# Expert loop: rows turned by VectorE in 32x32 blocks, gate/up products of both visits ahead of both down products

### What is the reference?

```python
def expert_block(args):
    xblk, e = args
    hid = jax.nn.silu(xblk @ w_gate[e]) * (xblk @ w_up[e])
    return hid @ w_down[e]

yb = lax.map(expert_block, (xb, block_e)).reshape(rows, d)
out = jnp.zeros((n_tok + 1, d), t.dtype).at[slot_tok].add(yb * slot_gate[:, None].astype(yb.dtype))
```

### What was edited?

The rows are turned by VectorE straight from the gathered rows in SBUF to `xT`, in 32x32 blocks: 16 instructions of 32 partitions x 256 elements for the long visit and 8 for the short one. TensorE's transposes of rows, the PSUM tile that they wrote and VectorE's copies are gone. TensorE now makes the gate/up products of both visits and then both down products; the short down product has a PSUM bank of its own. VectorE turns the rows of turn i + 1 during turn i, and GpSimd gathers the rows of turn i + 2 ahead of the stores of turn i. SyncE asks for weights in the new order of use. The diff, without the lines that only declare or drop semaphores:

```diff
         hid, silu = by(room[1][:, 0:DE], P), by(room[1][:, DE:DE + 2 * P], P)
         silu_s, hid_s = (room[1][:, o:o + 2 * P] for o in (6 * P, 8 * P))
         hidT_s, yo_s = by(room[1][:, 10 * P:12 * P], P), room[1][:, 12 * P:16 * P]
-        T = psum("rows_turned", [P, KT, P])
         H = [psum(f"gate_up{i}", [P, 4, P]) for i in range(2)]
-        Y = psum("down", [P, 2, 512])
+        Y, Ys = psum("down", [P, 2, 512]), psum("down_short", [P, 512])
         Hs, Ts = psum("gate_up_short", [P, 2, 2 * P]), psum("hid_turned", [P, 4, P])
         flat = lambda x: x[:, :, :].rearrange("p a b -> p (a b)")
         before, total = flat(Hs)[:, 0:N * NE].rearrange("p (t e) -> p t e", t=N), flat(Ts)[:, 0:NE]
...
                     gate_up(0, 0, e, new)
                     gate_up(0, 1, e, new)
                     sp.wait_ge(rows_in[0], 16)
+                    e_s, new_s = expert(0, 1), other(0, 1)
+                    gate_up(1, 0, e_s, new_s)
+                    gate_up(1, 1, e_s, new_s)
                     down(0, e, new)
-                    e, new = expert(0, 1), other(0, 1)
-                    gate_up(1, 0, e, new)
-                    gate_up(1, 1, e, new)
-                    down(1, e, new)
+                    down(1, e_s, new_s)
 
                 def weights(i):
                     e, new = expert(i, 0), other(i, 0)
                     sp.wait_ge(h_full, i * 4 + 4)
                     gate_up(0, 0, e, new)
                     gate_up(0, 1, e, new)
+                    e_s, new_s = expert(i, 1), other(i, 1)
+                    sp.wait_ge(hs_full, i + 1)
+                    gate_up(1, 0, e_s, new_s)
+                    gate_up(1, 1, e_s, new_s)
                     sp.wait_ge(y_full, i * 2 + 2)
                     down(0, e, new)
-                    e, new = expert(i, 1), other(i, 1)
-                    sp.wait_ge(hs_full, i + 1)
-                    gate_up(1, 0, e, new)
-                    gate_up(1, 1, e, new)
                     sp.wait_ge(ys_full, i + 1)
-                    down(1, e, new)
+                    down(1, e_s, new_s)
 
                 if last:
                     sp.dma_start(g2[:, :], g.mods[l, 0:1, 5 * D:6 * D].to_broadcast([P, D])).then_inc(g2_in, 16)
...
 
                 def around(i):
                     s.enter(i, 4)
-                    pool.wait_ge(turned[1], i + 1)
-                    fetch(i + 1, 1)
-                    store(i, 0)
-                    pool.wait_ge(turned[0], i + 2)
-                    fetch(i + 2, 0)
-                    released(i, 0)
-                    store(i, 1)
-                    released(i, 1)
+                    for q in range(2):
+                        pool.wait_ge(xT_ready[q], i + 2)
+                        fetch(i + 2, q)
+                    for q in range(2):
+                        store(i, q)
+                    for q in range(2):
+                        released(i, q)
 
                 fetch(0, 0)
                 fetch(0, 1)
-                pool.wait_ge(turned[0], 1)
-                fetch(1, 0)
+                for q in range(2):
+                    pool.wait_ge(xT_ready[q], 1)
+                    fetch(1, q)
                 n = each_turn(pool, around)
-                pool.wait_ge(rows_in[0], n * 16 + 32)
-                pool.wait_ge(rows_in[1], n * 16 + 16)
+                for q in range(2):
+                    pool.wait_ge(rows_in[q], n * 16 + 32)
 
             @block.vector
             def _(v):
...
                 step(tt(g.gate[:, 0:N, 1], g.gate[:, 0:N, 0], eexp[:, :], ALU.mult))
                 done()
 
-                def turn_copy(i, q):
-                    v.wait_ge(turned[q], i + 1)
-                    for h in range(2):
-                        c = nc.vector.tensor_copy(xT[q][:, 4 * h:4 * h + 4, :], T[:, 4 * h:4 * h + 4, 0:P if q == 0 else HP])
-                    c.then_inc(xT_ready[q], 1)
+                QUAD = 32
+
+                def turn_rows(i, q):
+                    v.wait_ge(rows_in[q], i * 16 + 16)
+                    for r in range((P if q == 0 else HP) // QUAD):
+                        rows = slice(r * QUAD, (r + 1) * QUAD)
+                        for c in range(P // QUAD):
+                            src = xg[q][rows, c * QUAD * KT:(c + 1) * QUAD * KT].rearrange("r (p k) -> r k p", k=KT)
+                            tr = nc.vector.transpose(xT[q][c * QUAD:(c + 1) * QUAD, :, rows], src)
+                    tr.then_inc(xT_ready[q], 1)
 
                 nc.vector.engine_nop().then_inc(hid_done, 2)
                 nc.vector.engine_nop().then_inc(hid_s_done, 1)
...
                     for j in range(JT):
                         v.wait_ge(silu_done, i * 4 + j + 1)
                         nc.vector.tensor_tensor(hid[:, j, :], silu[:, j % 2, :], H[j % 2][:, 1, :], ALU.mult).then_inc(hid_done, 1)
-                    turn_copy(i, 1)
+                    turn_rows(i + 1, 0)
+                    v.wait_ge(silu_s_done, i + 1)
+                    nc.vector.tensor_tensor(hid_s[:, :], silu_s[:, :], Hs[:, 1, :], ALU.mult).then_inc(hid_s_done, 1)
+                    turn_rows(i + 1, 1)
                     if last:
                         v.wait_ge(yo_free[0], i + 1)
                         for h in range(2):
                             v.wait_ge(y_full, i * 2 + h + 3)
                             tt(yo[:, h * 512:(h + 1) * 512], Y[:, h, :], g2[:, h * 512:(h + 1) * 512], ALU.mult).then_inc(y_done, 1)
-                    v.wait_ge(silu_s_done, i + 1)
-                    nc.vector.tensor_tensor(hid_s[:, :], silu_s[:, :], Hs[:, 1, :], ALU.mult).then_inc(hid_s_done, 1)
-                    turn_copy(i + 1, 0)
-                    if last:
                         v.wait_ge(yo_free[1], i + 1)
                         v.wait_ge(ys_full, i + 2)
-                        tt(yo_s[:, :], Y[:, 0, :], g2_s[:, :], ALU.mult).then_inc(ys_done, 1)
+                        tt(yo_s[:, :], Ys[:, :], g2_s[:, :], ALU.mult).then_inc(ys_done, 1)
 
                 if last:
                     v.wait_ge(g2_in, 48)
-                turn_copy(0, 0)
+                turn_rows(0, 0)
+                turn_rows(0, 1)
                 each_turn(v, products)
 
             @block.scalar
...
                     for j in range(JT):
                         act.wait_ge(h_full, i * 4 + j + 5)
                         nc.scalar.activation(silu[:, j % 2, :], H[j % 2][:, 0, :], ACT.Silu).then_inc(silu_done, 1)
+                    act.wait_ge(hs_full, i + 2)
+                    nc.scalar.activation(silu_s[:, :], Hs[:, 0, :], ACT.Silu).then_inc(silu_s_done, 1)
+
+                    def long_half(h):
+                        act.wait_ge(y_full, i * 2 + h + 3)
+                        nc.scalar.activation(yo[:, h * 512:(h + 1) * 512], Y[:, h, :], ACT.Copy).then_inc(y_done, 1)
+
                     if not last:
                         act.wait_ge(yo_free[0], i + 1)
-                        for h in range(2):
-                            act.wait_ge(y_full, i * 2 + h + 3)
-                            nc.scalar.activation(yo[:, h * 512:(h + 1) * 512], Y[:, h, :], ACT.Copy).then_inc(y_done, 1)
-                    act.wait_ge(hs_full, i + 2)
-                    nc.scalar.activation(silu_s[:, :], Hs[:, 0, :], ACT.Silu).then_inc(silu_s_done, 1)
+                        long_half(0)
                     act.wait_ge(hid_s_turned, i + 1)
                     nc.scalar.activation(hidT_s[:, :, :], Ts[:, 0:2, :], ACT.Copy).then_inc(hidT_s_ready, 1)
                     if not last:
+                        long_half(1)
                         act.wait_ge(yo_free[1], i + 1)
                         act.wait_ge(ys_full, i + 2)
-                        nc.scalar.activation(yo_s[:, :], Y[:, 0, :], ACT.Copy).then_inc(ys_done, 1)
+                        nc.scalar.activation(yo_s[:, :], Ys[:, :], ACT.Copy).then_inc(ys_done, 1)
 
                 each_turn(act, outputs)
...
                 mm.then_inc(slots_summed, 1)
                 pe.wait_ge(slots_ready, 1)
 
-                def turn(i, q, ks):
-                    if ks[0] == 0:
-                        pe.wait_ge(rows_in[q], i * 16 + 16)
-                        if q:
-                            take_wait(pe, taken)
-                    rows = P if q == 0 else HP
-                    for k in ks:
-                        tr = nc.tensor.transpose(T[:, k, 0:rows], xg[q][0:rows, k::KT], g.k[0:rows, K_ID:K_ID + rows])
-                    if ks[-1] == KT - 1:
-                        tr.then_inc(turned[q], 1)
-
                 def experts(i):
                     pe.wait_ge(xT_ready[0], i + 1)
                     pe.wait_ge(g_in[0], i * 16 + 16)
...
                             for k in range(KT):
                                 mm = nc.tensor.matmul(H[j % 2][:, o, :], wgu[0][:, o, k, j * P:(j + 1) * P], xT[0][:, k, :], start=k == 0, stop=k == KT - 1)
                         mm.then_inc(h_full, 1)
-                    turn(i, 1, range(KT))
```

(35 more changed lines are left out.)

### Where does the old version spend its time?

One profiled execution on the slowest core, in us unless ns is written; L12 is line 12 of the kernel. 1 busy time (PEld: TensorE's weight loads), 2 busy tenths in 40 slices (PEclk: granted clock), 3 DMA queues, 4 the chain that ended last, 5 costly groups with the idle time before them and its releaser, 6 DMA issues. The chain is left out here.

```text
span 2562.7 us, 38976 instructions
## 1 busy us (share of the span) xinstructions
PE 2329.0 (91%) x15060; PEld 1624.8 (63%) x15060; DVE 944.2 (37%) x2319; ACT 417.6 (16%) x1063; POOL 477.7 (19%) x614
## 2 busy tenths in 40 slices
PE   7999889997599999999949997999399999999995
PEld 6899755654466666666629994555266666666652
DVE  1777656666411110110126566566611111111115
ACT  1011133331011111111111113232000000000002
POOL 0000014444011111111111111344111111111114
PEclk9999889998699999999979998999699999999997
DMA  9655430001779999999832103100299999999955
GB/s 368 198 167 165 150 116 17 17 26 49 270 303 398 389 396 384 384 396 401 339 129 107 42 26 128 51 26 17 101 393 390 394 385 390 388 387 385 385 228 215
DMA packets 130992, 608.69 MB, mean 238 GB/s; under 512 B 20841, under 2 KB 23913, under 8 KB 112209
## 3 DMA queue, kind: packets, MB, share of 16 engines
q1 hardware_dynamic: 113456, 569.60, 57.5%
q0 software_dynamic: 16864, 37.78, 3.9%
q10 hardware_dynamic: 576, 0.02, 0.0%
HBM read 599.39 MB, written 42.02 MB: 250 GB/s over the span
## 5 line engine op out<-in xcount | busy, mean ns | idle before, releaser
L2063 PEld LDWEIGHTS gate_up<-room,w_gate_up 128*128 128x128 f32 x4608 | 521.6, 193 | 31.6 <-issue 31.6
L2063 PE MATMUL gate_up<-room,w_gate_up 128*128 128x128 f32 x4608 | 528.4, 277 | 3.2 <-DVE room L1943 3.2
L2072 PE MATMUL down<-w_down,room 128*128 128x512 f32 x576 | 256.8, 599 | 0.0
L2080 PE MATMUL gate_up_short<-w_gate_up,room 128*64 128x512 f32 x1152 | 255.1, 595 | 0.0
L1952 DVE TENSOR_TENSOR room<-room,gate_up 128x128 f32<-128x128 f32 x144 | 41.5, 288 | 539.4 <-ACT room L1983 539.4
L2080 PEld LDWEIGHTS gate_up_short<-w_gate_up,room 128*64 128x64 f32 x1152 | 79.4, 137 | 171.3 <-issue 171.3
L2072 PEld LDWEIGHTS down<-w_down,room 128*128 128x128 f32 x576 | 106.5, 190 | 123.0 <-issue 120.5
L1674 POOL COPY rows_idx<-slot_token 128x1 int32 (+1 forms) x78 | 14.3, 183 | 766.1 <-PE rows_turned L2050 709.7
L1960 DVE TENSOR_TENSOR room<-room,gate_up_short 128x256 f32<-128x256 f32 x36 | 15.2, 421 | 369.1 <-ACT room L1990 369.1
L2093 PE MATMUL down<-w_down,room 128*64 128x512 f32 x576 | 131.5, 598 | 11.9 <-ACT room L1992 11.9
L1454 PE MATMUL proj<-w_out,mixT 128*128 128x512 f32 x288 | 129.5, 592 | 0.0
(11 more groups left out here) (385 smaller groups left out, 3260.5 us busy)
## 6 DMA issues: line engine op xcount, KB each, us to landing
w_gate_up<-in_w_exp_gate SPq DMA_DIRECT2D x72, 2048.0 KB, 8.8
w_gate_up<-in_w_exp_up SPq DMA_DIRECT2D x72, 2048.0 KB, 13.4
w_down<-in_w_exp_down SPq DMA_DIRECT2D x72, 2048.0 KB, 12.2
ada_w<-in_w_ada SPq DMA_DIRECT2D x96, 512.0 KB, 4.7
h_rows<-h SPq DMA_DIRECT2D x18, 512.0 KB, 2.6
w_out<-in_w_out SPq DMA_DIRECT2D x2, 4096.0 KB, 13.4
w_in<-in_w_in SPq DMA_DIRECT2D x2, 3072.0 KB, 20.6
xn<-expert_rows SPq DMA_DIRECT2D x10, 512.0 KB, 4.1
```

Source lines behind the costliest of these rows:

```text
L2063: mm = nc.tensor.matmul(H[j % 2][:, o, :], wgu[0][:, o, k, j * P:(j + 1) * P], xT[0][:, k, :], start=k == 0, stop=k == KT - 1)
L2072: mm = nc.tensor.matmul(Y[:, h, :], hid[:, j, :], wd[0][:, j, h * 512:(h + 1) * 512], start=j == 0, stop=j == JT - 1)
L2080: mm = nc.tensor.matmul(Hs[c * HP:(c + 1) * HP, :, :], xT[1][:, k, :], wgu[1][:, :, k, c * 2 * P:(c + 1) * 2 * P], start=k == 0, stop=k == ...
```

### How fast was the old version?

| what | value |
|---|---|
| time, three runs | 2565.18, 2564.91, 2562.45 us; median 2564.91 |
| span of the profiled execution | 2562.7 us |
| its own busy time: PE / PEld / DVE / ACT / POOL | 2329.0 / 1624.8 / 944.2 / 417.6 / 477.7 us |
| expert loops on the time line | about 690 to 1288 us and 1861 to 2498 us |
| gate/up products, long (L2063), 4608 matmuls | 528.4 us plus what overlaps |
| down products, long (L2072) | 256.8 us |
| gate/up products, short (L2080) | 255.1 us |
| down products, short (L2093) | 131.5 us |
| transposes of rows (L2050), 592 | 90.7 us |
| VectorE's copies of the turned rows (L1943), 148 | 76.2 us |
| longest wait of PE in the loop of layer 0 | 0.3 us, 16 times, L2093 for ACT L1992 |
| TensorE's granted clock in the loops | 1.00 |

### What was expected?

TensorE bounds the loops before, the DMA engines after: 33.3 us a turn, taken as 33.5 us for imperfect overlap. Saving 36 x 1.7 = 61 us gives 2504 us, range 2482 to 2545 us.

### Faster or slower?

The kernel now needs 1.5% less time.

The change makes the kernel 1.5% faster: a median of 2523.98 us (2521.88 to 2527.64, four runs) against 2563.68 us for the kernel before on the same chips. The ratio is 0.9853, with a 95% interval of 0.9838 to 0.9867; the medians differ by about 40 us.

The account below looks back on a forecast made before the run.

Parts of the forecast that it names:

- all time with transposes lies on the path: Expert loops, TensorE: removing 1.1 + 1.7 = 2.8 us of transposes and wait leaves TensorE alone needing 32.4 us a turn.
- the DMA engines become the limit: Expert loops: with both gate/up pairs asked for early, 13.7 MB a turn at about 412 GB/s takes 33.3 us.
- the block transposes take 0.42 us each and fit: VectorE, each turn: 16 long-visit transposes take about 6.7 us, 8 short ones 3.4 us, within some 10 us of room.
- The rival: Expert loops: block transposes of 0.9 us make TensorE wait, a turn 37.2 us, about 2638 us; slower had chance 0.09.
- all 36 turns gain 1.7 us: Both expert loops: every turn falls to 33.5 us, 36 x 1.7 = 61 us less in all.

### Why was the prediction right in direction and 20 us too low?

The forecast was 2504 us, 2.4% less than before; 2524.0 us were measured, 1.5% less. If "the same" is taken as within 2%, this outcome had been given a chance of only 0.05.

The main cause of the outcome: a turn of the expert loop falls from 35.18 to 33.34 us, and to 33.6 us on average with the turns in which weights are late, since TensorE loses 2 us of row transposes a turn and the new order of products leaves only a wait of 0.75 us in their place. The order gives the larger part of the gain: with the new order and the transposes still on TensorE a turn took 34.29 us and the kernel 2532.1 us. The block transposes don't pay without it: with them and the old order a turn took 34.91 us and the kernel 2569.3 us, slower than before. On top of the new order they save 22 us in 32 turns, but the two starts of the loops take 11 us of it and the stage between the loops 7 us, so that the kernel comes to 2524.0 us, 8 us better than with the order alone (4.6 us between the profiled executions).

**That all time with transposes lies on the path, 2.8 us a turn.** As a sum this held: with only 8 of the long rows' 16 block transposes ahead of the product of the short `hid` and half of the down weights left out, every turn took 32.37 us, and 32.4 us had been forecast for TensorE alone. The reasoning behind it was incomplete, and the good sum is partly luck. It credited the gain to the removed transposes and saw one wait of 0.3 us. Of the 2.8 us, 0.89 come from the new order alone (35.18 to 34.29 us) and 1.92 from the transposes in that order (34.29 to 32.37 us). In the old order the transposes also covered two more waits, and with them gone and the order kept, TensorE stood still for 2.2 us a turn. The new order is what turns removed work into time.

**That the DMA engines become the limit at about 33.3 us.** This held as a mechanism. 32 turns averaged 33.6 us, TensorE began to wait for weights, and taking its wait for VectorE away gained nothing: 2529.2 us, again 33.6 us on average. With only 10.5 MB instead of 12.6 MB of weights a turn that kernel took 2489.3 us. The size came out well because two terms were both a little high: 13.7 MB a turn at 412 GB/s had been assumed, and the 16 turns of layer 1 moved 13.5 MB each (33.46 us) at 404 GB/s. The DMA engines moved 402 GB/s over 560 us of the loop of layer 1. The Trainium skill, "DMA: Bandwidth & Descriptors", section "Measured (HBM→SBUF, 128 partitions, SWDGE, issued from GpSimd)", states 425 GB/s for one transfer of 16 MB while the other core of the pair is idle. The loop is another case, with 2 MB transfers that SyncE asks for and small rows among them, and its 402 GB/s lie 5% below that figure; a window of 2.2 us in the kernel before reached 434 GB/s.

**That the block transposes take 0.42 us each and fit.** This term was mis-sized. They take 0.632 us, 16 of them 10.3 us and not 6.7. The room for them had been read rightly as some 10 us, but 10.3 us and the 0.42 us of the product behind them don't fit in it: the product of the short `hid` comes late and TensorE waits 0.75 us in nearly every turn. It cost little in the end, because the weights would have held the turns at the same average, as the run without this wait shows (2529.2 us). That was luck, since the two terms had been worked out apart. The rival, a transpose so dear that the kernel gets slower, lay at 0.9 us.

**That all 36 turns gain 1.7 us.** This is the step that failed. The 61 us forecast in this way stand against 36.9 us between the two profiled executions, 24 us less. The 32 turns that follow the two first ones, 16 in each layer, gave 50.4 us, near the 54 forecast for them. The first turn has nothing to hide its rows behind: its product waited 10.5 us from the landed rows where TensorE's transposes and two copies need 3.5 us. The two starts took 7.1 us more than before instead of 3.4 us less, which is 10.5 of the 24 us. The last turn of layer 0 with the mixers of layer 1 took 4.0 us more instead of 1.7 us less; in this stretch the kernel after has a stop of TensorE of 4.1 us, whose cause is open. The rest is 4.0 us in the 32 turns, 3.1 us ahead of the first loop and 1.0 us in the last turn and the end.

With only the first long rows turned by TensorE, the kernel took 2503.6 us, the time that had been predicted, but that close a match is partly luck. Its profiled execution is 22.1 us shorter than that of the kernel after, with 13.4 us of it in the two starts. Another 7 us are in the stage between the loops, where this kernel doesn't have the stop, and 3 us are ahead of the first loop; elsewhere it takes 1.3 us more. Ahead of the first loop all kernels have the same code, and the profiles scatter from 655.5 to 660.7 us, so that part isn't explained by the change.

### What carries over to other kernels?

Work that looks removable on the busiest engine may be covering a wait: before taking it away, list what each product behind it waits for, and change the order so that another long product covers that wait. A slower engine that works a turn ahead costs little in the loop, as long as other products don't queue behind it (here that was 0.75 us a turn), but its full latency ahead of the first turn, so the prologue may need the fast path even where the loop doesn't. When two resources are both nearly full, as TensorE and the DMA engines were here, a saving on one is worth at most the distance to the other.

### What did the runs show of the hardware?

A block transpose of float32 on VectorE (32 partitions x 256 elements, SBUF to SBUF) took 615 to 645 ns, where a copy of 256 elements a partition out of PSUM took 420 ns. Turning a 128 x 1024 tile took VectorE 10.3 us, against 1.0 us on TensorE plus 1.3 us of copies on VectorE. The Trainium skill, "VectorE: DVE Perf Modes", section "Rules for kernel authors", advises TensorE for a 128x128 transpose where PSUM may be the destination. For one tile by itself these numbers agree, and at the start of a loop TensorE was the better choice. Inside the loop, where TensorE was the busiest engine, the slower path on VectorE gave the shorter turn, 33.34 us against 34.29 us in the same order of products.

In the kernel after, the DMA engines moved 402 GB/s over 560 us of the loop of layer 1, with a DMA share of 0.99, and 417 GB/s in one window of 33 us late in layer 0, with a share of 1.01.

TensorE can stop for 4.1 us with no wait that the profile names. In the kernel after, a 16 KB transfer of the instruction queue falls into these 4 us, which looks like a late load of code. But such a transfer also falls into the first 6 to 7 us of the same stage in two kernels that don't stop there (first rows by TensorE, new order alone), and 17 empty instructions ahead of the loops didn't move the stop. Its cause is open.
